# Encoder block with MoE on one core: routing constants on SyncE, last scatters inside the expert block, expert biases laid out by the host

## The chip, the cores and the metric

The kernel runs on one NeuronCore of one Trainium2 chip. The metric is the device time of one execution in microseconds; lower is better. The time before is the median of three runs, 2403.13 us (2403.08 to 2403.88).

## What is computed

One layer of an encoder on 1024 tokens of width 1024 plus 16 learned meta tokens, all in float32. Cut to what matters here:

```
h = concat(meta_tokens, x)
proj = rms_norm(h, attn_norm_g) @ w_in
y_a = windowed_gqa(...)            # 8 heads, +-128 tokens, sink logit, ALiBi
y_b = latent_attention(...)        # 8 heads, dense
h = h + concat(y_a, y_b) @ w_out
m = rms_norm(h, ffn_norm_g)
logits = m @ router_w + router_b                     # 32 experts, top 4
top_logit, top_idx = top_k(logits, 4); gate = softmax(top_logit)
# for each (token, expert) chosen:
g = m @ w_gate[e] + b_gate[e]; u = m @ w_up[e] + b_up[e]
y += gate * (clamped_swiglu(g, u) @ w_down[e] + b_down[e])
out = h + y, meta tokens dropped
```

## The kernel before

Three stages follow each other, each a block of five engine programs, written out by hand with semaphores. A block ends when all five engines have come to its end; each engine drains first, and the next block starts for all at once.

**`project`** makes the queries, keys and values. The change doesn't touch it.

**`attend`** (lines 552 to 1021 and TensorE's part to 1196) goes through 8 tiles of 128 tokens. A tile has 12 steps (`UNITS`: 8 dense heads, 4 pairs of windowed heads), a step `n` is tile `t` and place `i` in it, and each engine has its own loop over the steps. Step by step TensorE makes scores, VectorE the negated row maxima, ScalarE the exponentials, and TensorE transposes and sums. The output projection of a tile (line 1161) comes at step 3 of the tile after it, and its routing (`norm`, `choose`, `slots`) two tiles after it, so that the router's weights are first used in the third tile's steps. VectorE's program begins (lines 928 to 933) with a wait for the band bias and the sinks (`const_in`), two memsets, a wait for all ten routing constants (`route_in`, 160), line 932, which multiplies the router's weights by the norm's gains, and `take_meta(0)` (lines 885 and 886). The ten constants are issued by ScalarE, ahead of everything else that it does there (lines 787 and 793): the gains `g_ffn` as 1024 single numbers, `router_w` in 1024 rows of 32 numbers, and eight small arrays. SyncE loads the band bias, the sinks, `v_meta`, two tiles of `x` and `w_out`, and then stores each tile's sum (line 759) and normalized rows (line 750). GpSimd scatters for each tile, in four indirect DMAs of 128 pairs (token, gate), into the slot table (`scatter` at line 776), after VectorE's `slots` has set the pairs. At its end SyncE waits for all stores and GpSimd for all scatters. VectorE's last step (line 1021) writes `owner_i`, which says which expert is worked on in which turn.

**`experts`** has 32 turns, one expert each, with 130 to 176 token slots for the 15 fullest and 128 for the others. Three queues matter:

- SyncE loads `masks` and then, turn by turn, six weight chunks of 2 MB (gate and up, each in two halves with rows of 2 KB, then down in two halves with rows of 4 KB) into a ring of nine (line 1333). From the tenth chunk on it waits until TensorE has freed a place. Between the chunks come the down biases (lines 1350 and 1356).
- GpSimd clears `x_rows`, waits for `masks`, and fetches turns 0 and 1: a load of the turn's part of the slot table (lines 1393 and 1397), then a gather of these tokens' rows (lines 1401 and 1407). After each turn it adds the results into the output with an indirect DMA.
- ScalarE loads the gate and up biases, 32 rows of 4 KB each (line 1489), and four small arrays for the plan of left-over tokens (`plan_in`, line 1492).

TensorE transposes the biases (line 1715), VectorE copies them into `biasT` (line 1610) and works out the plan (`plan_left`, from line 1582), with four small matmuls of TensorE in it (lines 1719 to 1723). Behind these on TensorE stand the transposes of turn 0's tokens (line 1649), and behind the plan on VectorE the copies of these (line 1572). Then TensorE's `gate_up(0)` (line 1679) starts; it also waits for the plan's end (`left_ready`).

```
sp.dma_start(dst, src.rearrange("one (k p) n -> p (one k) n", p=P)).then_inc(w_here[s], 16)   # 1333
act.dma_start(bias_rows[:, i, :], io[name]).then_inc(bias_in, 16)                             # 1489
```

Of the kernel before, what the change touches and what calls it, by code (L numbers as in the profile page):

```python
# [24 lines left out]
P = 128  # L25
# [519 lines left out]


def window(t):

    return (P if t == 0 else 0), (BAND - P if t == TILES - 1 else BAND)


def attend(nc, io, keep):
# [7 lines left out]
    with ExitStack() as ctx:  # L560
# [49 lines left out]
        slot_f = m.sb("slot_f", [P, TOPK])  # L610
        slot_i = m.sb("slot_i", [P, 2, TOPK], U32)
        pair = m.sb("pair", [P, 2, TOPK, 2], I32)
        key_row = m.sb("key_row", [E, E])
# [38 lines left out]
        router_set = m.sem("router_set")  # L652
        sum_out = [m.sem(f"sum_out{i}") for i in range(2)]
        rows_out = m.sem("rows_out")
        squared = m.sem("squared")
# [8 lines left out]
        ranked = m.sem("ranked")  # L664
        slots_ready = m.sem("slots_ready")
        scattered = [m.sem(f"scattered{i}") for i in range(2)]
        placed = m.sem("placed")
# [59 lines left out]
        with nc.Block() as block:  # L727

            @block.sync
            def _(sp):  # L730
                sp.dma_start(band_bias[:], io["band_bias"]).then_inc(const_in, 16)
                sp.dma_start(sink[:], io["swa_sink"][0].partition_broadcast(P)).then_inc(const_in, 16)
                sp.wait_ge(v_meta_zero, 1)
                for h in range(MLA_HEADS):
                    sp.dma_start(v_meta[h * META:(h + 1) * META, h, :], mla_v[0:META, MT, h, :]).then_inc(v_meta_in, 16)

                def load(t):
                    sp.dma_start(resid[:, t % 2, :], io["x"][0, t * P:(t + 1) * P, :]).then_inc(resid_in[t % 2], 16)

                load(0)  # L740
                load(1)
                for g in range(SWA_KV):
                    sp.dma_start(w_out[g * HD:(g + 1) * HD, 0:PAIRS, :],
                                 io["w_out"][0, g * PAIRS * HD:(g + 1) * PAIRS * HD, :].rearrange("(j d) n -> d j n", d=HD))\
                        .then_inc(w_out_in, 16)
                sp.dma_start(w_out[:, PAIRS:DC, :], io["w_out"][0, SWA_HEADS * HD:, :].rearrange("(k p) n -> p k n", p=P))\
                    .then_inc(w_out_in, 16)
                def store_rows(r):
                    sp.wait_ge(h_normed, r + 1)
                    sp.dma_start(io["rows"][r * P:(r + 1) * P, :], normed[:]).then_inc(rows_out, 16)  # L750

                for t in range(TILES):
                    if t >= 1:
                        store_rows(t - 1)
                        if t + 1 < TILES:
                            sp.wait_ge(sum_out[(t - 1) % 2], 16 * ((t + 1) // 2))
                            load(t + 1)
                    sp.wait_ge(attn_added, t + 1)
                    sp.dma_start(io["acc"][t * P:(t + 1) * P, :], resid[:, t % 2, :]).then_inc(sum_out[t % 2], 16)
                store_rows(TILES - 1)  # L760
                for b in range(2):
                    sp.wait_ge(sum_out[b], 16 * (TILES // 2))
                sp.wait_ge(rows_out, 16 * TILES)

            @block.gpsimd
            def _(pool):
# [5 lines left out]
                pool.wait_ge(y_zeroed, 32)  # L772
                for r in range(TILES):
                    pool.wait_ge(slots_ready, r + 1)
                    for k in range(TOPK):
                        pool.indirect_dma_start(  # L776
                            out=io["table"],
                            out_offset=bass.IndirectOffsetOnAxis(ap=slot_i[:, r % 2, k:k + 1], axis=0),
                            in_=pair[:, r % 2, k, :], in_offset=None,
                            bounds_check=E * CAP - 1, oob_is_err=False).then_inc(scattered[r % 2], 16)  # L780
                for b in range(2):
                    pool.wait_ge(scattered[b], 16 * TOPK * (TILES // 2))

            @block.scalar
            def _(act):
                with nc.allow_non_contiguous_dma(reason="a gain per partition, 4 KiB in all"):
                    act.dma_start(keep["g_ffn"][:], io["ffn_norm_g"][0].rearrange("(k p) -> p k", p=P)).then_inc(route_in, 16)
                for dst, src in ((w_router[:], io["router_w"][0].rearrange("(k p) n -> p k n", p=P)),
                                 (b_router[:], io["router_b"][0].partition_broadcast(P)),
                                 (tri[:], io["tri"]), (expert_no[:], io["expert_no"]), (rev_no[:], io["rev_no"]),  # L790
                                 (base_no[:], io["base_no"]), (expert_col[:], io["expert_col"]),
                                 (rev_col[:], io["rev_col"]), (token_no[:], io["token_no"])):
                    act.dma_start(dst, src).then_inc(route_in, 16)

                def copy_T(key, out, src):
# [80 lines left out]
            def _(dve):  # L876
# [51 lines left out]
                dve.wait_ge(const_in, 32)  # L928
                v.memset(ones[:], 1.0)
                v.memset(earlier[:], 0.0)  # L930
                dve.wait_ge(route_in, 160)
                v.tensor_tensor(w_router[:], w_router[:], spread(keep["g_ffn"][:], E), ALU.mult).then_inc(router_set, 1)
                take_meta(0)
                for n in range(STEPS):
# [67 lines left out]
                    if i == 9 and t < TILES:  # L1002
                        dve.wait_ge(exp_done, t * UNITS + MLA_HEADS)
                        link(v.tensor_tensor(mla_inv[:], real_sum[:], meta_sum[:], ALU.add))
                        v.reciprocal(mla_inv[:], mla_inv[:]).then_inc(mla_inverse, 1)
                    r = t - 2
                    if i == OUT and r >= 0:
                        norm(r)
# [210 lines left out]
def experts(nc, io, keep):  # L1219
# [7 lines left out]
    with ExitStack() as ctx:  # L1227
# [7 lines left out]
        x_rows = m.sb("x_rows", [P, 2, D])  # L1235
        bias_rows = m.sb("bias_rows", [E, 2, FF])
        biasT = m.sb("biasT", [P, E, 2 * FC])
# [38 lines left out]
        plan_in = m.sem("plan_in")  # L1276
        bias_T = m.sem("bias_T")
        bias_done = m.sem("bias_done")
        blocks_ready = m.sem("blocks_ready")
# [40 lines left out]
        with nc.Block() as block:  # L1320

            @block.sync
            def _(sp):
# [35 lines left out]

                sp.dma_start(masks[:], io["masks"]).then_inc(masks_in, 16)  # L1360
                for at in range(TURNS):
# [24 lines left out]
            def _(pool):  # L1386
                token_last = pool.to_reg(SEQ - 1)
                row_last = pool.to_reg(SEQ + TRASH - 1)
                part_last = [pool.to_reg((SEQ + TRASH) * n - 1) for n in (4, 2)]
                nc.gpsimd.memset(x_rows[:], 0.0).then_inc(x_zero, 1)  # L1390

# [61 lines left out]
                nc.gpsimd.memset(spare[:], 0.0).then_inc(stepped, 1)  # L1453
                pool.wait_ge(masks_in, 16)
                pool.wait_ge(x_zero, 1)
                fetch(0)
                fetch(1)
                for b in range(TURNS):
                    add(b)
                    pool.wait_ge(added, 16 * (b + 1))  # L1460
                    if wide(b):
                        pool.wait_ge(added_b, 16 * (wides(b) + 1))
                    if b + 2 < TURNS:
                        fetch(b + 2)
# [22 lines left out]
            def _(act):  # L1487
                for i, name in enumerate(("b_gate", "b_up")):
                    act.dma_start(bias_rows[:, i, :], io[name]).then_inc(bias_in, 16)
                for dst, src in ((widths[:], io["widths"][0:E, :]), (block_no[:], io["block_no"]),  # L1490
# [35 lines left out]
            def _(dve):  # L1526
# [76 lines left out]

                link = chain(dve, dve_own)
                v.memset(hidden[:], 0.0).then_inc(hidden_zero, 1)
                dve.wait_ge(hidden_zero, 1)
                v.memset(ones[:], 1.0)
                dve.wait_ge(bias_T, 1)
                for i, add in enumerate((0.0, 1.0)):
                    last = v.tensor_scalar(biasT[:, :, i * FC:(i + 1) * FC].rearrange("p e f -> p f e"),  # L1610
                                           ya_bank[:, 0, i * FC * E:(i + 1) * FC * E].rearrange("p (f e) -> p f e", e=E),
                                           add, None, ALU.add)
                link(last)
                plan_left()
# [26 lines left out]
            def _(pe):  # L1641
# [68 lines left out]

                pe.wait_ge(bias_in, 32)
                for i in range(2):
                    for f in range(FC):
                        c = (i * FC + f) * E
                        last = nc.tensor.transpose(ya_bank[:, 0, c:c + E], bias_rows[:, i, f * P:(f + 1) * P], ident[0:E, 0:E])
                last.then_inc(bias_T, 1)
                pe.wait_ge(plan_in, 64)
# [28 lines left out]
def program(nc, io):  # L1746
    with ExitStack() as ctx:
# [6 lines left out]
            "placing": m.sb("placing", [E, E]),  # L1754
            "owner_i": m.sb("owner_i", [P, TURNS], I32),
        }
        with nc.Block() as block:
# [98 lines left out]
```

## Time and profile before

| | |
|---|---|
| median of three runs | 2403.13 us (2403.08 to 2403.88) |
| the profiled execution's own time | 2413.96 us |
| its span | 2412.2 us |
| TensorE matmul busy | 2273.2 us, 94% |
| VectorE, ScalarE, GpSimd busy | 32%, 19%, 9% |
| DMA queue of SyncE (q1) | 181888 packets, 449.27 MB |
| DMA queue of GpSimd (q0) | 16080 packets, 38.27 MB |
| DMA queue of ScalarE (q10) | 6640 packets, 2.31 MB |

The page cuts the span into 40 slices of about 60.3 us and gives each engine's busy share in tenths. The timeline gives instructions in order of time, with the idle time ahead of one and who ended it in brackets. In the timeline and the lists PE is TensorE, PEld its weight load, DVE is VectorE, ACT ScalarE, POOL GpSimd and SP SyncE; a q behind the name is the engine's own instruction queue, as for the issue of a DMA.

### The profile page before, as it was taken

To read this page: it belongs to the slowest core of one execution; us is meant where nothing else is said; L and a number is where in the kernel's file an instruction comes from. 1 tells how busy PE (TensorE), PEld (TensorE's weight loads), DVE (VectorE), ACT (ScalarE), POOL (GpSimd) and SP (SyncE) were. 2 spreads that over 40 slices of the span, in tenths; PEclk is the share of its full clock that TensorE was granted. 3 is DMA by queue.
4 is the path that set the end of the run, shared out by engine and by line. 5 is a ranking of instruction groups with operands and counts; after the bars stand their busy time and mean duration, and the time that the engine had idled before them with its cause. 6 is when DMAs were issued, how large, how long until landed. Compare 5 with 4: busy or idle time off the path is not lost.

```text
span 2412.2 us, 36916 instructions
## 1 busy us (share of the span) xinstructions
PE 2273.2 (94%) x15252; PEld 1706.2 (71%) x15252; DVE 778.6 (32%) x2243; ACT 459.0 (19%) x1148; POOL 218.0 (9%) x249
## 2 busy tenths in 40 slices
PE   6999399999999849999999999999999999999997
PEld 3554266666666547788877887788788787887875
DVE  3555244444444422222222222222222222222221
ACT  2333144344444300000000000000010000100000
POOL 0000000000000020111111121111000000000000
PEclk9999599999999959999999999999999999999999
DMA  4000500000000059778887899889989989899881
GB/s 153 24 4 1 159 1 10 27 27 27 27 28 19 27 201 359 249 267 272 293 297 269 291 313 315 282 294 321 341 309 337 346 310 338 313 332 345 308 306 18
DMA packets 204777, 492.25 MB, mean 204 GB/s; under 512 B 17312, under 2 KB 21184, under 8 KB 204432
## 3 DMA queue, kind: packets, MB, share of 16 engines
q1 hardware_dynamic: 181888, 449.27, 50.9%
q0 software_dynamic: 16080, 38.27, 6.9%
q10 hardware_dynamic: 6640, 2.31, 0.4%
q8 instruction: 123, 2.02, 0.3%
q14 instruction: 46, 0.38, 0.0%
HBM read 464.59 MB, written 29.82 MB: 205 GB/s over the span
## 4 chain that ended last, share of the span: by engine, by line
PE 62%; DMA 1%; issue 0%; POOL 0%; DVE 0%; ACT 0%; POOLq 0%; ACTq 0%
PE gu_bank L1679 40%; PE ya_bank L1693 18%; PE yb_bank L1706 3%; PE xa_bank L1649 1%; PE xb_bank L1657 0%; DMA x_rows<-ffn_rows,tab 0%; DMA tab_b<-slot_table 0%; DMA masks<-in_masks 0%; POOL out_y L1433 0%; ACT y_rows L1503 0%; POOLq L1413 0%; DVE y_rows L1561 0%; DVE xT L1577 0%; POOL tab_b L1397 0%; ACTq L1515 0%
## 5 line engine op out<-in xcount | busy, mean ns | idle before, releaser
L1679 PEld LDWEIGHTS gu_bank<-xT,ring 128*128 128x128 f32 x8192 | 965.0, 191 | 15.7 <-issue 15.7
L1679 PE MATMUL gu_bank<-xT,ring 128*128 128x128 f32 (+10 forms) x8192 | 968.5, 281 | 1.0 <-DVE xT L1577 1.0
L1693 PE MATMUL ya_bank<-ring,hidden 128*128 128x512 f32 x1024 | 446.2, 594 | 0.0
L1693 PEld LDWEIGHTS ya_bank<-ring,hidden 128*128 128x128 f32 x1024 | 192.0, 190 | 230.0 <-issue 225.5
L1538 DVE TENSOR_SCALAR g_in<-gu_bank,bias_cur 128x128 f32<-128x128 f32 (+10 forms) x256 | 92.1, 360 | 684.5 <-PE gu_bank L1679 684.5
L1497 ACT ACTIVATE sig<-g_in 128x128 f32<-128x128 f32 (+10 forms) x256 | 81.0, 317 | 876.8 <-DVE g_in L1538 876.8
L1561 DVE TENSOR_TENSOR y_rows<-ya_bank,b_row 128x512 f32<-128x512 f32 x64 | 41.2, 686 | 383.2 <-PE ya_bank L1693 383.2
L484 PE MATMUL proj_bank<-w_in_sb,normT 128*128 128x512 f32 (+3 forms) x432 | 150.0, 501 | 13.7 <-DVE w_in_sb L369 12.9
L1040 PE MATMUL score_bank<-mla_kT,mla_qT 96*128 96x512 f32 x256 | 138.2, 667 | 0.0
L1433 POOL DMA_INDIRECT out_y<-y_rows,tab x32 | 51.8, 1620 | 952.8 <-ACT y_rows L1503 952.8
L1503 ACT ACTIVATE y_rows<-y_rows,tab 128x512 f32<-128x512 f32 x64 | 42.7, 714 | 478.2 <-DVE y_rows L1561 478.2
L484 PEld LDWEIGHTS proj_bank<-w_in_sb,normT 128*128 128x128 f32 (+1 forms) x432 | 70.9, 182 | 82.6 <-issue 79.1
L952 DVE TENSOR_REDUCE real_max<-score_bank 128x1 f32<-128x1024 f32 x64 | 78.3, 1224 | 119.4 <-PE score_bank L1040 119.2
L1161 PE MATMUL score_bank<-w_out_sb,mixedT 128*128 128x512 f32 x256 | 112.0, 595 | 1.6 <-issue 1.6
L797 ACT COPY probsT<-act_bank 128x512 f32<-128x512 f32 (+2 forms) x96 | 51.9, 541 | 247.3 <-PE act_bank L1063 201.4
L1161 PEld LDWEIGHTS score_bank<-w_out_sb,mixedT 128*128 128x128 f32 x256 | 48.0, 190 | 60.4 <-issue 60.4
L1541 DVE TENSOR_SCALAR u_in<-gu_bank,bias_cur 128x128 f32<-128x128 f32 (+10 forms) x256 | 89.8, 351 | 0.0
L1063 PEld LDWEIGHTS act_bank<-ident_sb,probs 128*128 128x128 f32 x256 | 33.3, 150 | 72.0 <-ACT probs L810 47.0
L776 POOL DMA_INDIRECT slot_table<-pair,slot_i x32 | 31.4, 981 | 573.8 <-DVE slot_i L917 566.5
L1550 DVE SCALAR_TENSOR_TENSOR hidden<-u_in,g_sig 128x128 f32<-128x128 f32 (+10 forms) x256 | 76.8, 300 | 8.8
L1040 PEld LDWEIGHTS score_bank<-mla_kT,mla_qT 96*128 96x128 f32 x256 | 47.8, 205 | 44.6 <-issue 44.6
L1063 PE MATMUL act_bank<-ident_sb,probs 128*128 128x128 f32 x256 | 42.4, 291 | 34.6 <-ACT probs L810 34.5
(245 smaller groups left out, 1809.5 us busy)
## 6 DMA issues: line engine op xcount, KB each, us to landing
ring<-in_w_gate SPq DMA_DIRECT2D x64, 2048.0 KB, 13.1
ring<-in_w_up SPq DMA_DIRECT2D x64, 2048.0 KB, 11.1
ring<-in_w_down SPq DMA_DIRECT2D x64, 2048.0 KB, 13.5
b_row<-in_b_down SPq DMA_DIRECT2D x32, 512.0 KB, 10.1
w_in_sb<-in_w_in SPq DMA_DIRECT2D x8, 592.0 KB, 8.9
xt<-in_x SPq DMA_DIRECT2D x8, 512.0 KB, 3.9
resid<-in_x SPq DMA_DIRECT2D x8, 512.0 KB, 4.3
out_y<-resid SPq DMA_DIRECT2D x8, 512.0 KB, 2.6
```

What stands on the lines that cost most here:

```text
L484: last = nc.tensor.matmul(proj_bank[0:n, part, 0:c1 - c0], normT[:, t % 2, k, 0:n], w_in[:, k, c0:c1], start=(k == 0), stop=(k == DC - 1))
L952: link(v.tensor_reduce(real_max[:, n % 2:n % 2 + 1], score_bank[:, j % 2, :], AX.X, ALU.max))
L1040: last = nc.tensor.matmul(bank[:, half * 512:(half + 1) * 512], mla_qT[:, i, cols(t)], mla_kT[:, i, half * 512:(half + 1) * 512], start=Tr ...
L1063: last = nc.tensor.transpose(bank[:, k * P:(k + 1) * P], probs[:, n % 2, (4 * g + k) * P:(4 * g + k + 1) * P], ident[:])
L1161: last = nc.tensor.matmul(score_bank[:, j % 2, half * 512:(half + 1) * 512], mixedT[:, k, :], w_out[:, k, half * 512:(half + 1) * 512], st ...
L1497: nc.scalar.activation(sig[:, f % 2, 0:width], g_in[:, f % 2, 0:width], ACT.Sigmoid, scale=ALPHA)\
L1538: v.tensor_scalar(g_in[:, f % 2, 0:width], gu_bank[:, f % 2, 0:width], bias_cur[:, f:f + 1], LIMIT, ALU.add, ALU.min).then_inc(g_ready, 1)
L1541: v.tensor_scalar(u_in[:, f % 2, 0:width], gu_bank[:, f % 2, 256:256 + width], bias_cur[:, FC + f:FC + f + 1], 1.0 + LIMIT, ALU.add, ALU.min)\
L1550: v.scalar_tensor_tensor(hidden[:, s, 0:width], u_in[:, s % 2, 0:width], 1.0 - LIMIT, g_sig[:, s % 2, 0:width], ALU.max, ALU.mult).then_in ...
L1679: last = nc.tensor.matmul(gu_bank[:, f % 2, i * 256:i * 256 + width], w[:, k, c * P:(c + 1) * P], xT[:, k, 0:width], start=(k == 0), stop= ...
L1693: last = nc.tensor.matmul(ya_bank[:, h, :], hidden[:, k, 0:P], w[:, k % 4, h * 512:(h + 1) * 512], start=(k == 0), stop=(k == FC - 1))
L1706: last = nc.tensor.matmul(yb_bank[j * q:(j + 1) * q, 0:c], hidden[:, k, P:P + q], w[:, k % 4, j * c:(j + 1) * c], start=(k == 0), stop=(k ...
```

## The change

- The ten routing constants are issued by SyncE, behind `w_out`, and no longer by ScalarE. The host lays `ffn_norm_g` out as `g_ffn` (128 rows of 8 numbers), so its load is one row per partition.
- VectorE's two memsets, its wait for `route_in` and line 932 move from ahead of the first step into step `UNITS + 6`, in the second tile.
- The last tile's four scatters, GpSimd's wait for all scatters, and the waits for the stored rows and the stored sums go from the end of the attention block into GpSimd's program of the expert block: scatters and the rows' wait ahead of the first fetch, the sums' wait and the one for `masks` ahead of the first add. The tiles and semaphores that they need are kept over both blocks.
- The host lays `b_gate` and `b_up` out by partition (128 rows of 256 numbers), and ScalarE loads them straight into `biasT`, in which gate and up stand side by side for each expert. `bias_rows`, the 16 transposes and the two copies of VectorE go; what stays is one addition of 1 to the up half.
- `masks` is loaded by ScalarE behind the biases, and not by SyncE ahead of the weights. `x_rows` is cleared by VectorE and not by GpSimd.

```diff
+def scatter_slots(pool, io, keep, r):
+
+    pool.wait_ge(keep["slots_ready"], r + 1)
+    for k in range(TOPK):
+        pool.indirect_dma_start(
+            out=io["table"], out_offset=bass.IndirectOffsetOnAxis(ap=keep["slot_i"][:, r % 2, k:k + 1], axis=0),
+            in_=keep["pair"][:, r % 2, k, :], in_offset=None,
+            bounds_check=E * CAP - 1, oob_is_err=False).then_inc(keep["scattered"][r % 2], 16)
...
+                for dst, src in ((keep["g_ffn"][:], io["g_ffn"]),
+                                 (w_router[:], io["router_w"][0].rearrange("(k p) n -> p k n", p=P)),
+                                 (b_router[:], io["router_b"][0].partition_broadcast(P)),
+                                 (tri[:], io["tri"]), (expert_no[:], io["expert_no"]), (rev_no[:], io["rev_no"]),
+                                 (base_no[:], io["base_no"]), (expert_col[:], io["expert_col"]),
+                                 (rev_col[:], io["rev_col"]), (token_no[:], io["token_no"])):
+                    sp.dma_start(dst, src).then_inc(route_in, 16)
...
                 store_rows(TILES - 1)
-                for b in range(2):
-                    sp.wait_ge(sum_out[b], 16 * (TILES // 2))
-                sp.wait_ge(rows_out, 16 * TILES)
...
-                for r in range(TILES):
...
-                for b in range(2):
-                    pool.wait_ge(scattered[b], 16 * TOPK * (TILES // 2))
+                for r in range(TILES - 1):
+                    scatter_slots(pool, io, keep, r)
...
                 dve.wait_ge(const_in, 32)
-                v.memset(ones[:], 1.0)
-                v.memset(earlier[:], 0.0)
-                dve.wait_ge(route_in, 160)
-                v.tensor_tensor(w_router[:], w_router[:], spread(keep["g_ffn"][:], E), ALU.mult).then_inc(router_set, 1)
                 take_meta(0)
...
+                    if n == UNITS + 6:
+                        v.memset(ones[:], 1.0)
+                        v.memset(earlier[:], 0.0)
+                        dve.wait_ge(route_in, 160)
+                        v.tensor_tensor(w_router[:], w_router[:], spread(keep["g_ffn"][:], E), ALU.mult)\
+                            .then_inc(router_set, 1)
...
-                sp.dma_start(masks[:], io["masks"]).then_inc(masks_in, 16)
...
-                nc.gpsimd.memset(x_rows[:], 0.0).then_inc(x_zero, 1)
...
                 nc.gpsimd.memset(spare[:], 0.0).then_inc(stepped, 1)
-                pool.wait_ge(masks_in, 16)
+                scatter_slots(pool, io, keep, TILES - 1)
+                for b in range(2):
+                    pool.wait_ge(keep["scattered"][b], 16 * TOPK * (TILES // 2))
+                pool.wait_ge(keep["rows_out"], 16 * TILES)
                 pool.wait_ge(x_zero, 1)
                 fetch(0)
                 fetch(1)
+                pool.wait_ge(masks_in, 16)
+                for b in range(2):
+                    pool.wait_ge(keep["sum_out"][b], 16 * (TILES // 2))
...
                 for i, name in enumerate(("b_gate", "b_up")):
-                    act.dma_start(bias_rows[:, i, :], io[name]).then_inc(bias_in, 16)
+                    act.dma_start(biasT[:, :, i * FC:(i + 1) * FC], io[name].rearrange("p (e f) -> p e f", f=FC))\
+                        .then_inc(bias_in, 16)
+                act.dma_start(masks[:], io["masks"]).then_inc(masks_in, 16)
...
+                v.memset(x_rows[:], 0.0).then_inc(x_zero, 1)
...
-                dve.wait_ge(bias_T, 1)
-                for i, add in enumerate((0.0, 1.0)):
...
-                link(last)
+                dve.wait_ge(bias_in, 32)
+                link(v.tensor_scalar(biasT[:, :, FC:2 * FC], biasT[:, :, FC:2 * FC], 1.0, None, ALU.add))
                 plan_left()
...
+    inputs["g_ffn"] = np.asarray(inputs.pop("ffn_norm_g"))[0].reshape(DC, P).T
+    for name in ("b_gate", "b_up"):
+        inputs[name] = np.asarray(inputs[name])[0].reshape(E, FC, P).transpose(2, 0, 1).reshape(P, E * FC)
```

## Rows read from the trace of the kernel before

**Rows 1.** The page, busy tenths in 40 slices: TensorE and its clock.
```profile
PE   6999399999999849999999999999999999999997
PEclk9999599999999959999999999999999999999999
```

**Rows 2.** Windows: stretch, its us, busy us of each engine, clock, DMA share, GB/s.
```profile
935.14:1000.00 64.86, 64.86 (x362) 49.37 (x361) 17.30 (x48) 5.15 (x12) 8.48 (x10) 1.00 0.87 294
```

**Rows 3.** Timeline, attention entry: start us, us, engine, line, operation, [idle before, releaser].
```profile
272.25 0.17 DVE L929 MEMSET ones<- 128x128 f32 x1 [15.18 <-DMA sink<-in_swa_sink]
...
288.35 1.28 ACT L808 ACT_TABLE_LOAD   x1 [30.15 <-issue]
293.64 0.42 DVE L932 TENSOR_TENSOR w_router<-w_router,g_ffn 128x256 f32<-128x256 f32 x1 [21.15 <-DMA token_no<-in_token_no]
293.98 0.28 DVE L885 COPY meta_s<-swa_bank 128x128 f32<-128x128 f32 x1
...
297.62 1.11 PE L1063 MATMUL act_bank<-ident_sb,probs 128*128 128x128 f32 x4 [28.85 <-ACT probs L810]
```

**Rows 4.** Timeline, expert entry.
```profile
859.84 0.18 DVE L1021 CAST owner_i<-mla_bank 128x32 int32<-128x32 f32 x1
...
864.57 0.98 POOL L776 DMA_INDIRECT slot_table<-pair,slot_i  x1 [0.31 <-issue]
870.03 0.33 SPq L1360 DMA_DIRECT2D masks<-in_masks  x1
...
871.41 0.42 SPq L1333 DMA_DIRECT2D ring<-in_w_gate  x1
...
874.05 0.59 POOL L1393 DMA_DIRECT2D tab<-slot_table  x1 [1.95 <-issue]
...
878.54 0.18 DVE L1582 TENSOR_TENSOR picked_e<-placing,widths 32x32 f32<-32x32 f32 x1 [2.27 <-DMA tri_e<-in_tri]
...
882.15 0.63 PE L1723 MATMUL yb_bank<-inside,offset 32*128 32x64 f32 x2
...
889.80 1.97 PE L1649 MATMUL xa_bank<-ident_sb,x_rows 128*128 128x128 f32 x8 [7.02 <-DMA x_rows<-ffn_rows,tab]
...
893.74 11.56 PE L1679 MATMUL gu_bank<-xT,ring 128*128 128x176 f32 x56 [0.96 <-DVE xT L1577]
```

**Rows 5.** Line 727 (block's end): GpSimd's drain, ns min/median/max, start.
```profile
L727 POOLq DRAIN  x1: 2847/2847/2847, 866.9 to 866.9; - x1
```

**Rows 6.** The chain that ended last, expert entry: start us, us, what.
```profile
875.24 6.18 DMA tab_b<-slot_table
...
882.22 7.53 DMA x_rows<-ffn_rows,tab
```

**Rows 7.** Line 1161 (output projection): ns min/median/max, first and last start.
```profile
L1161 PE MATMUL score_bank<-w_out_sb,mixedT x256: 592/592/697, 355.4 to 837.4; 128*128 128x512 f32 x128
```

**Rows 8.** Line 776 (scatters, 830 to 960 us): issue to landing.
```profile
DMA to landing us min/median/max: 2.1/2.1/3.3
```

**Rows 9.** DMA queues, 258 to 300 us: packets, MB, share of 16 engines.
```profile
q10 hardware_dynamic: 3040, 0.29, 6.8%
```

**Rows 10.** DMA queues, 290 to 292 us.
```profile
q10 hardware_dynamic: 1204, 0.18, 52.5%
q1 hardware_dynamic: 67, 0.21, 27.2%
```

**Rows 11.** DMA queues, 274 to 278 us.
```profile
q1 hardware_dynamic: 220, 0.87, 101.9%
q10 hardware_dynamic: 220, 0.00, 6.9%
```

**Rows 12.** DMA queues, 880 to 884 us.
```profile
q1 hardware_dynamic: 753, 1.54, 102.3%
```

**Rows 13.** DMA queues, 870 to 873 us.
```profile
q10 hardware_dynamic: 144, 0.27, 30.1%
q1 hardware_dynamic: 162, 0.07, 13.9%
```

More of the change, by code:

```diff
@@ L610, in attend @@
         slot_f = m.sb("slot_f", [P, TOPK])
-        slot_i = m.sb("slot_i", [P, 2, TOPK], U32)
-        pair = m.sb("pair", [P, 2, TOPK, 2], I32)
+        slot_i, pair = keep["slot_i"], keep["pair"]
         key_row = m.sb("key_row", [E, E])
@@ L652, in attend @@
         router_set = m.sem("router_set")
-        sum_out = [m.sem(f"sum_out{i}") for i in range(2)]
-        rows_out = m.sem("rows_out")
+        sum_out, rows_out = keep["sum_out"], keep["rows_out"]
         squared = m.sem("squared")
@@ L664, in attend @@
         ranked = m.sem("ranked")
-        slots_ready = m.sem("slots_ready")
-        scattered = [m.sem(f"scattered{i}") for i in range(2)]
+        slots_ready, scattered = keep["slots_ready"], keep["scattered"]
         placed = m.sem("placed")
@@ L772, in _ @@
                 pool.wait_ge(y_zeroed, 32)
-                for r in range(TILES):
[L774 to L780, printed above, removed]
-                for b in range(2):
-                    pool.wait_ge(scattered[b], 16 * TOPK * (TILES // 2))
+                for r in range(TILES - 1):
+                    scatter_slots(pool, io, keep, r)
             @block.scalar
             def _(act):
[L786 to L793, printed above, removed]
                 def copy_T(key, out, src):
@@ L1235, in experts @@
         x_rows = m.sb("x_rows", [P, 2, D])
-        bias_rows = m.sb("bias_rows", [E, 2, FF])
         biasT = m.sb("biasT", [P, E, 2 * FC])
@@ L1276, in experts @@
         plan_in = m.sem("plan_in")
-        bias_T = m.sem("bias_T")
-        bias_done = m.sem("bias_done")
         blocks_ready = m.sem("blocks_ready")
@@ L1607, in _ @@
                 v.memset(ones[:], 1.0)
-                dve.wait_ge(bias_T, 1)
-                for i, add in enumerate((0.0, 1.0)):
-                    last = v.tensor_scalar(biasT[:, :, i * FC:(i + 1) * FC].rearrange("p e f -> p f e"),
-                                           ya_bank[:, 0, i * FC * E:(i + 1) * FC * E].rearrange("p (f e) -> p f e", e=E),
-                                           add, None, ALU.add)
-                link(last)
+                dve.wait_ge(bias_in, 32)
+                link(v.tensor_scalar(biasT[:, :, FC:2 * FC], biasT[:, :, FC:2 * FC], 1.0, None, ALU.add))
                 plan_left()
@@ L1709, in down @@
                         last.then_inc(yb_done, 1)
[L1711 to L1716, printed above, removed]
                 pe.wait_ge(plan_in, 64)
@@ L1755, in program @@
             "owner_i": m.sb("owner_i", [P, TURNS], I32),
+            "slot_i": m.sb("slot_i", [P, 2, TOPK], U32),
+            "pair": m.sb("pair", [P, 2, TOPK, 2], I32),
+            "slots_ready": m.sem("slots_ready"),
+            "scattered": [m.sem(f"scattered{i}") for i in range(2)],
+            "sum_out": [m.sem(f"sum_out{i}") for i in range(2)],
+            "rows_out": m.sem("rows_out"),
         }
@@ L1841 @@
     arrays, io = {}, {}
+    inputs = dict(inputs)
+    inputs["g_ffn"] = np.asarray(inputs.pop("ffn_norm_g"))[0].reshape(DC, P).T
+    for name in ("b_gate", "b_up"):
+        inputs[name] = np.asarray(inputs[name])[0].reshape(E, FC, P).transpose(2, 0, 1).reshape(P, E * FC)
     for name, a in {**inputs, **constants()}.items():
         a = np.ascontiguousarray(a)
-        if name in ("w_gate", "w_up", "w_down", "b_gate", "b_up", "b_down"):
+        if name in ("w_gate", "w_up", "w_down", "b_down"):
             a = a[0]
```

## Prediction, made before the changed kernel ran

> **What bounds the kernel now.** I read the page first: the slices show TensorE nearly always busy, except in slice 5 (3 tenths), slice 15 (4 tenths) and the edges [rows 1]. These two holes are the entries of the attention stage and of the expert stage, and the change works on both. From 935 us on TensorE is busy in every microsecond of the stretch read [rows 2], so what delays the first expert matmul delays the end by as much.
>
> Hole one, the timeline of the attention entry [rows 3]. VectorE's first wait (band bias and sinks, 15.18 us) ends at 272.25. Then it stands for 21.1 us on `route_in`, the ten routing constants, of which nothing is used before the routing of tile 0; line 932 runs at 293.64, the first real work (line 885) at 293.98. TensorE waits 28.85 us until 297.62.
>
> Hole two, the timeline of the expert entry [rows 4]. VectorE writes `owner_i` at 859.84; then only GpSimd is late: its last scatter is issued at 864.57, and a 2.85 us drain closes its block [rows 5]. The next block starts at 870.03. The chain then goes over GpSimd: masks, slot table (tab at 874.05, the last piece 6.18 us on its way from 875.24), gather (7.53 us) [rows 6], transposes at 889.80, first gate matmul at 893.74 [rows 4]. Beside it, and hidden, run biases and plan: VectorE starts the plan at 878.54, when `plan_in` has landed.
>
> **Part 1: routing constants off the first tile.** VectorE goes on with line 885 at 272.25 instead of 293.98: 21.7 us. ScalarE's table load, at 288.35 because its own DMA issues blocked it, moves to the block's start, under the same wait. Next late is nothing new: `const_in` stays at 272.25 (the removed ScalarE packets were short, below). The output weights are first used at 355.4 [rows 7], 83 us after that point, and their transfers fill the stretch to 291, where the first queue's packets run out [rows 10]. SyncE gets ten more issues behind them, but its next step is a wait for tile 0's result, after 355.4; the constants land near 295 and the new wait in step 18 comes tens of us later. It queues 0.42 us of line 932 and two short memsets on VectorE, which has idle time there; 0 to 0.7 us. I take -21.5.
>
> **Part 2: an earlier expert block.** Without GpSimd's waits the block ends with VectorE: 860.02 plus the 0.3 us between drain and start makes 860.4, so SyncE, ScalarE and VectorE start 9.6 us earlier. GpSimd hardly gains: its four scatters start where they started before, now inside the block, end issuing at about 866, and land among weight transfers. Alone such a scatter lands in 2.1 us [rows 8]; the slot-table loads beside weights took about 6. So the table is ready at 867 to 872; then 1.5 us of registers: tab goes out at 868.5 to 873.5, taken 872.5, against 874.05. This x chain alone would give a first gate matmul at about 892 (888 to 894), 1.5 us gained. The x_rows memset, now on VectorE, is over long before GpSimd waits for it; masks behind ScalarE's biases are awaited only ahead of the first add.
>
> **Part 3: biases from the host.** Removed: 16 transposes and two copies that were hidden. Added: two loads into `biasT[:, :, 0:8]` and `[:, :, 8:16]`, whose destination is 32 runs of 32 bytes in each of 128 partitions: 4096 runs each, 8192 in all. How runs become packets, the queue count of the attention entry tells [rows 9]: 3040 packets on ScalarE's queue q10 are the 1024 4-byte runs of g_ffn, the 1024 128-byte runs of w_router, 6 x 128 + 2 x 32 rows, and 16 closing packets for each of ten DMAs: 2048 + 832 + 160. One packet per run. And how two queues share: in 274 to 278 q1 moved 220 packets, mostly of 4 KB, and q10 220 of a few bytes [rows 11]. One for one, whatever their size. Alone, q10 is fast: when q1 ran dry (290 to 292) it moved 1204 in 2 us, 52.5% of 32 engine-us, 14 ns each [rows 10]; in the shared stretch 6.9% of 64 over 220 is 20 ns.
>
> So the biases go at the pace of the weight stream. On q10 stand 8192 + 32, masks 144, and the four plan loads 144 + 3 x 48 = 288: 8656 packets. On q1 stand nine chunks until SyncE must wait for TensorE: seven in 2 KB rows (7 x 1040), two in 4 KB rows (2 x 528), b_row 144, two b_more 160: 8640. Practically the same number, so `plan_in` lands when the whole ring of 18.9 MB (19.7 with the rows) is in, though only 4.2 MB are needed to begin. The stream: in 880 to 884 q1 moved 1.54 MB in 4 us, 385 GB/s [rows 12], so 51 us; weight packets began about 1.5 us behind the first ring issue [rows 4, 13], so at 862.9; end 914. GpSimd's gathers share it (two of 0.7 MB: +3.7): 917.6. ScalarE issues first, about 1.2 us ahead of the weights, and at 600 to 1100 packets a us gets some 900 packets ahead, 56 a ring (ring: one queue's lane on one of 16 engines), each 87 ns: -4.9, 912.7. The small packets' own time: 541 a ring, less 56, at 0 to 20 ns beyond their turn, taken 8: +3.9, 916.6; last packet to semaphore about 1: `plan_in` at 917.6.
>
> Behind it nothing changes: from 878.54 to 893.74 before, VectorE's plan, TensorE's four small matmuls, then transposes, which stand behind them on TensorE. Of these 15.2 us the wait for the gather falls away. What is left is the plan's chain of small steps (two round trips to TensorE), which the timeline has as 4.3 us, and the 3.94 us from 889.80 to 893.74 [rows 4]: 8.2. First gate matmul at 925.8, against 893.74: +32.1 (bounds: 20 ns and no lead +44, twice the lead and free packets +23). Everything behind it is TensorE-bound with a full ring, so nothing is won back.
>
> **Sum.** -21.5 + 32.1 = +10.6. On the profiled execution's own time (2413.96; the span is 1.8 shorter) 2424.6. The three timed runs have a median 10.8 below it, and I move them by the same amount: 2403.13 + 10.6 = 2413.7, taken 2414. If part of the profiled execution's extra 10.8 lies in these two holes, gain and loss both shrink.
>
> The Trainium skill, "DMA: Bandwidth & Descriptors", section "Queues, rings and completion order", says that an engine changes queues only at packet boundaries and that a packet holds some 9 to 17 descriptors. By that rule the 8192 runs would be about 630 packets, 39 turns a ring, an estimate of 4 us: the biases would be hidden and the sum would be that of rival 1.
>
> **Rivals.**
> 1. *Faster: the biases cost few turns.* Mechanism: several of the short runs go in one turn, or the packets are counted by the source, where a partition's 256 numbers are one run of 1 KB (128 packets a load); no DMA of the trace has its short runs on the destination side only. For it: that gap. Against it: 220 for 220 with 4-byte runs [rows 11], where the page's rule would have shown about ten times more for q10. It decides once the 8192 runs take fewer than about 250 turns a ring (`plan_in` by 884). Then the x chain sets the start: -21.5 - 1.5 = -23, 2380.
> 2. *Slower still: a short packet is dear.* In 870 to 873 q10's 144 packets took 30.1% of 48 engine-us [rows 13]; 64 are 4 KB rows at about 165 ns, which leaves some 50 ns for each of the 80 others. At 50 ns instead of 8, 485 packets add 20: 2434.
> 3. *Part 1 doesn't give what it says:* something else holds the first tile, such as `v_meta` or the table load. Half of it back would be -11: 2425. The timeline shows nobody else late before 294.
> 4. *No change:* both holes shrink and cancel, 2398 to 2408: a longer lead of q10 (a third of the turns) or a faster stream.
>
> **Chances.** Forecast 0.68 (2405 to 2426), rival 1 0.13, rival 2 0.07, rival 3 0.04, rival 4 0.08. Eight in ten: from rival 4's middle over the forecast to rival 2, 2401 to 2437, which leaves rival 1 and half of rival 4 out. A difference of 0.2%, 4.8 us, is about what can be told from no change here. Faster 0.14, same 0.10, slower 0.76.
>
> **What would show it.** Part 1 is right if VectorE's `take_meta` follows the wait for the sinks at once and TensorE's first transposes come near 276. Part 2: block start at 860.4 less 21.5, near 839. Part 3: q10 and q1 packets in equal numbers for 50 us behind it, VectorE's +1 on `biasT` and then the plan near 896, first gate matmul near 904, while the gather has landed some 35 us before and TensorE stands. It is wrong if q10 is empty within 20 us of the block's start; then the gather ends the wait and the time is about 2380.

## The result: slightly faster, where slower was forecast

The changed kernel takes 2398.11 us (median of 20 runs, 2394.85 to 2405.51) against 2403.22 us before (20 runs, 2395.26 to 2408.57): 5.1 us or 0.2% less, ratio 0.998 with a 95% interval of 0.9971 to 0.9989. The forecast was 2414 and the range 2401 to 2437, so both the sign and the range missed. Its profiled execution took 2405.51 us, its span is 2403.9 us, 8.3 less than before.

The page of the changed kernel, the two rows of busy tenths (before: [rows 1]) and the queue totals (packets, MB, share of 16 engines):

```profile
PE   6999799999999639999999999999999999999997
PEclk9999799999999859999999999999999999999999
q10 hardware_dynamic: 11872, 2.06, 0.5%
```

The first hole is filled from 3 tenths to 7. The second is no smaller, it lies earlier and is deeper: 6 and 3 tenths where 8 and 4 stood. ScalarE's queue q10 carries 11872 packets against 6640, with fewer bytes: 3040 went with the routing constants and 384 with the old bias and plan loads, and 8656 came, as counted in the prediction.

The timeline of the attention entry:

```profile
256.71 0.34 SPq L738 DMA_DIRECT2D band_bias<-in_band_bias  x1
256.72 1.28 ACT L803 ACT_TABLE_LOAD   x1 [0.27 <-PEq L216]
...
271.01 0.29 DVE L880 COPY meta_s<-swa_bank 128x128 f32<-128x128 f32 x1 [15.68 <-DMA sink<-in_swa_sink]
...
274.66 1.11 PE L1060 MATMUL act_bank<-ident_sb,probs 128*128 128x128 f32 x4 [7.79 <-ACT probs L805]
```

TensorE waits 7.79 us where it waited 28.85 [rows 3]; the table load runs at the block's start. The block itself began 1.7 us earlier in this execution (SyncE's first issue, 258.45 before), so of the 23.0 us at line 880 some 21.2 belong to the change.

The timeline of the expert entry (before: [rows 4]):

```profile
835.70 0.19 DVE L1018 CAST owner_i<-mla_bank 128x32 int32<-128x32 f32 x1
836.15 0.61 ACTq L1487 DMA_DIRECT2D biasT<-in_b_gate  x1
836.80 2.42 ACTq L1487 DMA_DIRECT2D biasT<-in_b_up  x1
...
837.56 0.43 SPq L1327 DMA_DIRECT2D ring<-in_w_gate  x1
...
841.00 0.98 POOL L551 DMA_INDIRECT slot_table<-pair,slot_i  x1 [0.30 <-issue]
...
848.35 0.59 POOL L1385 DMA_DIRECT2D tab<-slot_table  x1 [6.37 <-issue]
...
855.40 1.07 POOL L1393 DMA_INDIRECT x_rows<-ffn_rows,tab  x1 [5.34 <-DMA tab_b<-slot_table]
...
873.03 0.29 DVE L1610 TENSOR_SCALAR biasT<-biasT 128x256 f32<-128x256 f32 x1 [32.76 <-DMA biasT<-in_b_up]
877.64 0.18 DVE L1582 TENSOR_TENSOR picked_e<-placing,widths 32x32 f32<-32x32 f32 x1 [4.32 <-DMA tri_e<-in_tri]
...
885.76 40.94 PE L1676 MATMUL gu_bank<-xT,ring 128*128 128x176 f32 x256 [0.96 <-DVE xT L1577]
```

Read it from below. The first gate matmul stands 8.1 us behind the plan's first step, which `tri_e`, the last load on q10, released; VectorE had waited 32.76 us for the biases before. The gather, the bound before, was issued at 855.40; TensorE did not need it until 881.82. So the bound did change as forecast, but 41.5 us behind the block's start and not 57.

Why so early, the queues tell, in 836 to 838, 838 to 840, and 844 to 848 us:

```profile
q10 hardware_dynamic: 422, 0.01, 11.2%
...
q10 hardware_dynamic: 3315, 0.11, 93.1%
q1 hardware_dynamic: 55, 0.11, 34.5%
...
q1 hardware_dynamic: 671, 1.34, 97.6%
q10 hardware_dynamic: 669, 0.02, 11.1%
```

By 840 the short packets had 3,737 of their 8,656 out, and the weights 55: a lead of 3,680, where the prediction took 900. From 840 to 844 q10 moved 544 packets against 680 of q1 and so gave 136 of the lead back; from 844 on it is one for one, 669 to 671. The pace is that of the weights and not one of q10's own: where their rows are 4 KB, in 872 to 876 us, both queues move 379.

```profile
q1 hardware_dynamic: 379, 1.49, 95.0%
q10 hardware_dynamic: 379, 0.07, 9.5%
```

| from, to | before | after | change |
|---|---|---|---|
| start to attention block | 258.45 | 256.71 | -1.7 |
| to the first VectorE work there | 35.5 | 14.3 | -21.2 |
| to `owner_i` | 565.9 | 564.7 | -1.2 |
| to the expert block | 10.2 | 0.45 | -9.7 |
| to the first gate matmul | 23.7 | 49.6 | +25.9 |
| to the end | 1518.5 | 1518.1 | -0.3 |

The sum is -8.2, the difference of the spans (8.3) but for rounding. The first, third and last row are stretches that the change hardly touches; they differ between executions anyway (last section).

### The profile page after: what moved, and what is told of

It is laid out like the page before. It is cut to its first block, busy times and chain, and to the rows that moved or that the text cites. A ratio compares the mean times of both kernels' runs of the same rounds, so it can differ in the third digit from the quotient of the medians.

```text
span 2403.9 us, 36883 instructions
## 1 busy us (share of the span) xinstructions
PE 2267.3 (94%) x15236; PEld 1702.6 (71%) x15236; DVE 779.9 (32%) x2243; ACT 459.1 (19%) x1148; POOL 216.2 (9%) x248
## 3 DMA queue, kind: packets, MB, share of 16 engines
q10 hardware_dynamic: 11872, 2.06, 0.5%
## 4 chain that ended last, share of the span: by engine, by line
PE 63%; ACTq 1%; DMA 1%; DVE 0%; issue 0%; POOL 0%; ACT 0%; POOLq 0%; DVEq 0%
PE gu_bank L1676 40%; PE ya_bank L1690 18%; PE yb_bank L1703 3%; PE xa_bank L1646 1%; ACTq L1489 1%; DMA tri_e<-in_tri 1%; PE xb_bank L1654 0%; ACTq L1487 0%; ACTq L1492 0%; POOL out_y L1425 0%; ACT y_rows L1503 0%; DVE y_rows L1561 0%; PE yb_bank L1713 0%; DVE xT L1577 0%; PE yb_bank L1711 0%
## 5 line engine op out<-in xcount | busy, mean ns | idle before, releaser
L1676 PEld LDWEIGHTS gu_bank<-xT,ring 128*128 128x128 f32 x8192 | 964.6, 191 | 15.7 <-issue 15.7
L1547 DVE TENSOR_TENSOR g_sig<-g_in,sig 128x128 f32<-128x128 f32 (+10 forms) x256 | 74.4, 291 | 0.0
L1079 PE MATMUL mla_bank<-probsT,mla_v 128*64 128x128 f32 x1024 | 71.8, 284 | 0.0
```

The costliest lines, as they stand in the source:

```text
L1547: v.tensor_tensor(g_sig[:, s % 2, 0:width], g_in[:, s % 2, 0:width], sig[:, s % 2, 0:width], ALU.mult).then_inc(g_sig_ready, 1)
L1676: last = nc.tensor.matmul(gu_bank[:, f % 2, i * 256:i * 256 + width], w[:, k, c * P:(c + 1) * P], xT[:, k, 0:width], start=(k == 0), stop= ...
```

## Experiments

Every kernel was timed in five rounds beside the kernel before on the same chip; ratios are to that, with 95% intervals.

### Routing constants alone

The kernel before with part 1 only:

```diff
-                dve.wait_ge(route_in, 160)
-                v.tensor_tensor(w_router[:], w_router[:], spread(keep["g_ffn"][:], E), ALU.mult).then_inc(router_set, 1)
                 take_meta(0)
...
+                    if n == UNITS + 6:
...
+                        dve.wait_ge(route_in, 160)
```

> The kernel before with the routing constants moved alone (SyncE issues them, VectorE waits in the second tile). My theory: hole one gives 21 to 22 us at the first real VectorE work, and nothing behind it takes them back: 2381 to 2383 against 2403 before. Rival: half of it comes back within the attention stage or at the expert entry: 2390 or more.

Measured: 2381.81 us, ratio 0.9901 (0.9883 to 0.9919), 22 us less than the 2403.94 beside it, as expected. Nothing takes it back. Alone, this part of the change is worth more than four times the whole.

### Biases in their old form

The changed kernel with `bias_rows`, the transposes and the two copies again:

```diff
-                    act.dma_start(biasT[:, :, i * FC:(i + 1) * FC], io[name].rearrange("p (e f) -> p e f", f=FC))\
-                        .then_inc(bias_in, 16)
+                    act.dma_start(bias_rows[:, i, :], io[name]).then_inc(bias_in, 16)
```

ScalarE also waits there for the last stored sum, and `spare` is cleared behind the wait for the stored rows, because `bias_rows` shifts the tiles behind it onto memory that these stores read. Neither holds anything: the sum had landed.

> The changed kernel with the biases as in the kernel before (32 rows of 4 KB, transposes on TensorE, copies on VectorE), all else changed. My theory: the 8192 short runs hold the expert entry, so without them the x chain sets the first gate matmul, some 31 us behind the block's start (49.6 in the changed kernel): 19 us faster than the changed kernel, 2379. Rival: the scatters among the weight transfers and the later fetch hold the entry as well, and at most 5 us come back: 2393 or more.

Measured: 2381.26 us, ratio 0.9901 (0.9883 to 0.9919). The biases cost the changed kernel some 17 us by the medians, 19 by the two ratios (0.998 and 0.9901). The gate matmul's line and the gather's:

```profile
833.86 0.18 DVE L1018 CAST owner_i<-mla_bank 128x32 int32<-128x32 f32 x1
...
854.38 1.07 POOL L1396 DMA_INDIRECT x_rows<-ffn_rows,tab  x1 [5.64 <-DMA tab_b<-slot_table]
...
862.23 1.97 PE L1653 MATMUL xa_bank<-ident_sb,x_rows 128*128 128x128 f32 x8 [14.71 <-DMA x_rows<-ffn_rows,tab]
...
866.17 40.45 PE L1683 MATMUL gu_bank<-xT,ring 128*128 128x176 f32 x256 [0.96 <-DVE xT L1580]
```

TensorE waits for the gather again, and the gate matmul comes 32.3 us behind `owner_i`. Before it was 33.9, but in the kernel with part 1 alone, whose expert block is the old one, it was 32.7 (832.57 to 865.22). So where the gather is the bound, the expert block's 9.7 us earlier start brings between 0.3 and 1.6 us; the 1.5 of the prediction lies in that span, but single executions don't show it, and the times of the two kernels can't be told apart.

### Biases in whole rows

The changed kernel; the host lays gate and up of an expert side by side, and one load brings all of `biasT` in rows of 2 KB:

```diff
-                for i, name in enumerate(("b_gate", "b_up")):
-                    act.dma_start(biasT[:, :, i * FC:(i + 1) * FC], io[name].rearrange("p (e f) -> p e f", f=FC))\
-                        .then_inc(bias_in, 16)
+                act.dma_start(biasT[:].rearrange("p e f -> p (e f)"), io["b_both"]).then_inc(bias_in, 16)
```

> The changed kernel with one change of layout: the host puts gate and up of each expert side by side, so one load brings biasT whole in 128 rows of 2 KB instead of 8192 runs of 32 bytes. The same bytes, still no transposes. If the number of runs is the cost: as with the biases in their old form, 2378 to 2380. If it is the bytes, the host's layout or the missing transposes: no change to the changed kernel, 2398.

Measured: 2378.77 us, ratio 0.9893 (0.9876 to 0.991). The same bytes in 128 runs instead of 8192, and the gather is the bound:

```profile
PE xa_bank L1644 <- DMA x_rows<-ffn_rows,tab: 14.5, 1, 14.5
PE yb_bank L1708 <- DVE blocks L1584: 9.9, 1, 9.9
```

(TensorE's waits, 835 to 900 us: who for whom, us in total, times, longest.) It is the number of runs that costs.

### Host-laid biases alone

The kernel before with part 3 only; masks stay on SyncE.

> The kernel before with only the host-laid biases (two loads of 4096 runs of 32 bytes). Masks stand ahead of the weights on SyncE, everything else is as before. My theory: plan_in lands some 41 us behind the block's start and the first gate matmul comes at 49 to 50 us, against 23.7 before: 26 us slower, 2429. Rival: the runs are cheap where nothing else is changed, and the loss belongs to the scatters in the block: within 5 us of before.

Measured: 2429.66 us, ratio 1.0103 (1.0085 to 1.0121), 25.7 us slower. The timeline:

```profile
861.58 0.61 ACTq L1486 DMA_DIRECT2D biasT<-in_b_gate  x1
...
899.10 0.29 DVE L1607 TENSOR_SCALAR biasT<-biasT 128x256 f32<-128x256 f32 x1 [35.55 <-DMA biasT<-in_b_up]
902.04 0.18 DVE L1580 TENSOR_TENSOR picked_e<-placing,widths 32x32 f32<-32x32 f32 x1 [2.65 <-DMA tri_e<-in_tri]
...
910.17 5.33 PE L1673 MATMUL gu_bank<-xT,ring 128*128 128x176 f32 x17 [0.96 <-DVE xT L1575]
```

48.6 us from the block's start to the gate matmul, 23.7 before. The parts don't simply add: 22 less for part 1, 26 more for part 3. What makes 5 less of that is part 2. It was not run alone. It is worth little where the gather is the bound, but most of its 9.7 us where the biases are, because their issue moves with the block: from `owner_i` to the gate matmul it is 58.8 us here (851.37 to 910.17) and 50.1 in the changed kernel (835.70 to 885.76), 8.7 less. -22.1 + 25.7 - 8.7 = -5.1, and -5.1 was measured; that it meets to the tenth is chance, as each term is uncertain by some us.

### No lead for the short packets

The changed kernel; SyncE issues masks ahead of the weights, and ScalarE waits for them ahead of the biases:

```diff
+                sp.dma_start(masks[:], io["masks"]).then_inc(masks_in, 16)
                 for at in range(TURNS):
...
+                act.wait_ge(masks_in, 16)
                 for i, name in enumerate(("b_gate", "b_up")):
```

> The changed kernel in which ScalarE issues its two bias loads only after masks have landed (SyncE issues masks first, then the weights), so the short packets start together with the weight stream and not ahead of it. In the changed kernel q10 got some 3,680 of its 8,656 packets out before the weights flowed, and shared turns one for one from there. My theory: now all 8,512 pay a turn, and the first gate matmul comes 64 to 69 us behind the block's start instead of 49.6: 14 to 20 us slower than the changed kernel, 2412 to 2418. Rival: the short packets were held by something else than turns (generation of descriptors, writes of 32 bytes): only the delay of the issue, 3 us, 2401.

Measured: 2419.08 us, ratio 1.0065 (1.005 to 1.008), 1 us above the upper end of what was expected. The biases are issued 1.6 us behind the block's start (829.29; 3 were expected), together with the weights:

```profile
830.88 0.62 ACTq L1489 DMA_DIRECT2D biasT<-in_b_gate  x1
831.09 0.43 SPq L1327 DMA_DIRECT2D ring<-in_w_gate  x1
...
890.53 0.29 DVE L1611 TENSOR_SCALAR biasT<-biasT 128x256 f32<-128x256 f32 x1 [57.12 <-DMA biasT<-in_b_up]
...
900.44 14.73 PE L1677 MATMUL gu_bank<-xT,ring 128*128 128x176 f32 x78 [0.96 <-DVE xT L1578]
```

1.6 us later at the issue make 21.5 us more at the gate matmul (71.15 behind the block's start, 49.6 in the changed kernel). The queues between 834 and 850 us:

```profile
q1 hardware_dynamic: 2643, 5.35, 94.0%
q10 hardware_dynamic: 2709, 0.09, 11.3%
```

A small lead is left: by 834 q10 had 584 packets out and the weights 32, some 550. That is 3,130 less than in the changed kernel, 196 turns on each engine, which at 95 ns (worked out below) are an estimated 18.6 us; with the later issue 20.2 of the 21.5. It is near the case that the prediction described for the change itself, with 900 packets of lead and 65.4 us to the gate matmul. Of the 5.8 us above that, 1.6 are the later issue and an estimated 2.1 the smaller lead; by the other 2 the sum was too low elsewhere. One thing stays open: from 832.5 to 833.5 us, when only 3 weight packets went, q10 moved only 429 packets, with the engines some 22% busy. What held it there, this run does not show; it was not turns.

### The whole lead

The changed kernel; SyncE waits for the plan's loads, the last on ScalarE's queue, ahead of its first weight load:

```diff
+                sp.wait_ge(plan_in, 64)
                 for at in range(TURNS):
```

> The changed kernel in which SyncE waits for plan_in before the first weight load, so that ScalarE's 8,656 packets have the DMA engines alone. Theory: alone they take about 9 ns of an engine each, 5 us in all, plan_in lands 8 to 10 us behind the block's start, the weights of the first half 12 us after that, and the first gate matmul comes at 27 to 31 us: 2376 to 2380. Rival (cost in the packets themselves): plan_in still lands some 40 us behind the block's start and the weights come later still: 2410 or more.

Measured: 2373.95 us, ratio 0.9882 (0.9864 to 0.99), 24 us less than the changed kernel and 2 us below what was expected, with the same 8,656 packets. In 830 to 834 us of this kernel q10 had the engines almost alone:

```profile
q10 hardware_dynamic: 6283, 0.20, 87.3%
```

9 ns of an engine each (87.3% of 64 engine-us over 6283). The plan's first step runs 8.9 us behind the block's start, and the gate matmul 26.4 us behind it, with the weights the last to come:

```profile
837.87 0.18 DVE L1583 TENSOR_TENSOR picked_e<-placing,widths 32x32 f32<-32x32 f32 x1 [1.76 <-DMA tri_e<-in_tri]
...
839.20 0.43 SPq L1327 DMA_DIRECT2D ring<-in_w_gate  x1
...
855.39 40.06 PE L1677 MATMUL gu_bank<-xT,ring 128*128 128x176 f32 x256 [1.17 <-DMA ring<-in_w_up]
```

The scatters and the table load profit too: the table's load goes out 8.9 us behind the block's start, where it was 12.2. The entry is 23.2 us shorter (49.6 less 26.4), which accounts for the 24 of the medians; the span of this one execution is shorter by 31.6, because its attention stage was short too (last section).

### The band bias awaited where it is read

Whole-row biases, and:

```diff
-                dve.wait_ge(const_in, 32)
                 take_meta(0)
...
                             w0, w1 = window(t)
+                            if n == MLA_HEADS:
+                                dve.wait_ge(const_in, 32)
```

> The kernel with biases in whole rows, and VectorE's wait for band bias and sinks moved from its start to step 8, the first that reads them. Theory: hole one shrinks further, TensorE's first transposes come 7 to 8 us behind the block's start instead of 18: 10 us faster than the whole-row kernel, 2369. Rival: v_meta, the output weights or the band bias are late in their turn and take back 5 us or more: 2374 or more.

Measured: 2369.09 us, ratio 0.9852 (0.9832 to 0.9871), where the whole-row kernel had 0.9893, and once more in the comparison of the last kernel below:

> The kernel with whole-row biases and the wait at step 8 once more, on the same chip as the one whose weights wait for the slot table, to compare the two directly: 2369 on both theories.

Measured there: 2374.29 us, 5 us above the 2369 expected, beside a kernel before that was slower too (2406.06): ratio 0.9863 (0.9837 to 0.9888). Against the whole-row kernel the move brings 7 to 10 us by the ratios; the second interval overlaps that kernel's. VectorE's first work runs at 259.88, 3.6 us behind the block's start and not 14.3 or 15.2, and it now waits for TensorE and no DMA. TensorE's first transposes come 10.4 us behind the block's start (266.65; 7 to 8 were expected), in the whole-row kernel 18.9:

```profile
259.88 0.29 DVE L880 COPY meta_s<-swa_bank 128x128 f32<-128x128 f32 x1 [5.03 <-PE swa_bank L1027]
```

### Weights behind the scatters, and behind the table

Two further holds of SyncE's first weight load in that kernel:

```diff
+                for b in range(2):
+                    sp.wait_ge(keep["scattered"][b], 16 * TOPK * (TILES // 2))
```

> As the kernel with the wait for the band bias at step 8, and SyncE's first weight load waits until the last scatters have landed. Theory: the scatters land about 8 us behind the block's start instead of some 12, the fetch follows, and the first gate matmul comes 2 to 3 us earlier: 2366. Rival: the later weights hold the entry instead, or the fetch loses among them what the scatters won: 2369 or more.

Measured: 2369.18 us, ratio 0.9844 (0.9826 to 0.9863): no gain that can be told; 2366 was expected, and 2369 or more if the hold costs what it wins. The entry is 2.0 us shorter (28.5 us from ScalarE's first issue to the gate matmul, 30.5 without the hold).

```diff
+                sp.wait_ge(tab_in, 16)
```

> As the kernel with whole-row biases and the wait for the band bias at step 8, and SyncE's first weight load waits until the slot-table load of turn 0 has landed, so that only the gather runs beside the weights. Theory: table ready and weights issued 11 to 12 us behind the block's start, first gate matmul at 26 to 27 us as in the kernel whose weights waited for the plan (26.4), where it was 30.5: 4 us off the kernel with the wait at step 8, 2365. Rival: the weights of the first half become the bound and the early turns wait for later chunks, so that the gain is given back: 2368 or more.

Measured: 2366.76 us, ratio 0.9839 (0.9815 to 0.9863), beside 0.9863 of the kernel without the hold on the same chip; the intervals overlap, so whether the hold helps is open. The theory of its entry fell: 28.9 us, not 26 to 27. The gather still took 9.1 us among the weights, and then the weights were late:

```profile
829.59 0.43 SPq L1328 DMA_DIRECT2D ring<-in_w_gate  x1
829.99 1.07 POOL L1395 DMA_INDIRECT x_rows<-ffn_rows,tab  x1 [2.15 <-DMA tab_b<-slot_table]
...
846.47 13.81 PE L1676 MATMUL gu_bank<-xT,ring 128*128 128x176 f32 x76 [4.05 <-DMA ring<-in_w_up]
```

The four kernels from the whole lead on lie 1.2 to 1.6% below the kernel before, and by the same ratios 1.0 to 1.4% below the changed one.

## Why the prediction missed, step by step

- **Part 1, -21.5: right.** 21.2 in the trace, 22 alone. Nothing held the first tile but the wait for band bias and sinks, which the prediction had left in the sum, so rival 3 is out.
- **Part 2: right in its steps, its small gain not shown.** The block starts 0.45 us behind `owner_i` (0.56 forecast); the table's load goes out 12.2 us behind the block's start, 12.1 forecast. For the gather chain 1.5 us were forecast, and the runs allow 0.3 to 1.6. In this kernel the gather was not the bound, so the term did not count.
- **Part 3, which queue is the bound: right.** 8,656 packets, one for one with the weights, the plan as the last to land, 8.1 us from there to the gate matmul (8.2 forecast).
- **Part 3, the lead: this is the term that failed.** "ScalarE issues first, about 1.2 us ahead of the weights, and at 600 to 1100 packets a us gets some 900 packets ahead" was 3,680. Both factors were too small.
  - The pace: q10 moved 2,328 packets in the one us from 838 to 839. The 600 a us was the average of a stretch that q1 had 27.2% of [rows 10], not of q10 alone, and the 1100 came from its 14 ns a packet, for packets of some 150 bytes (0.18 MB over 1204). A packet of 32 bytes takes 9 ns on average. Even that gives 1,800 a us on 16 engines; the window counts 129.9% of them, so the packets' times overlap there.
  - The time alone: q10's first packets move at 837.5, the first weight packets at 839.1 and in numbers from 839.4, so it was 1.6 to 1.9 us and not 1.2. The two issues were 1.4 us apart (836.15, 837.56), and the weights then took 1.5 to 1.8 us to come.
  - The size: the lead's error is 2,780 packets, 174 turns on each engine. At 95 ns (16 engines over 671 packets in 4 us) that is an estimated 16.5 us. The plan came 41.5 us behind the block's start and not 57.2: 15.7. So the one term accounts for the miss: 10.6 forecast, less 15.7, is -5.1. That this meets the measured -5.1 to the tenth is luck: stretches that the change doesn't touch differ by 3 us in the two traces, and the run with a small lead shows the rest of the sum some 2 us off.
- The bound that was given for the lead, "twice the lead", was no bound: it was worked out from the estimate and not from a row. Where two streams race, the far bound is that all of the short one gets out first. Here the gate matmul came 71.2 us behind the block's start with a small lead and 26.4 with the whole one, 45 apart; the two bounds for part 3 were 21 apart.
- **Rival 1** (several runs in a turn) is refuted by 669 to 671 and by the run without a lead. The Trainium skill, "DMA: Bandwidth & Descriptors", section "Queues, rings and completion order", has some 9 to 17 descriptors in a packet; in these traces each 32-byte run takes a turn by itself (669 beside 671 rows of 2 KB), and the measurement decides. That an engine changes queues at packet boundaries, as the Trainium skill has it there, agrees with the trace: 379 to 379 and 669 to 671, one turn each. **Rival 2** (50 ns a packet) is refuted by 9 ns. **Rival 4** named what happened, a longer lead, at a third of the turns, for 2398 to 2408 and with a chance of 0.08. It was 43% (3,680 of 8,656), and the 2398.11 lies at that range's edge. The mechanism was in the text and was thought unlikely.

## What to carry to other kernels

A DMA whose one side is cut in short runs pays a turn for each beside a queue of long packets, here 95 ns beside rows of 2 KB instead of 9; lay both sides out whole (128 runs for 8192 brought some 19 us), or let it finish before the long stream starts. A start-up wait belongs where its data are first read: two such moves brought 22 and 7 to 10 us. And when two queues race, work out who has how many packets out before the other's first one lands: that lead set the sign of this change.

## What the hardware showed beyond this

- 1.6 us at the issue of 8,192 short packets were worth 21.5 us at the stage's start, since a packet that misses the free stretch costs a turn of 95 ns, with the 2 KB row that goes between two of them, and not 9.
- The attention stage, from VectorE's first work to `owner_i`, took 564.7 us in the changed kernel and 555.9 in the one with the whole lead, whose program is the same line for line up to there. TensorE's matmuls, 3910 in both, were busy 9.5 us longer, and the granted clock of the stretch was 0.95 of full speed and not 0.97. That is more than the change's effect, so the spans of single executions say nothing about differences of this size. Windows (stretch, us, busy of PE, PEld, DVE, ACT, POOL, clock, DMA, GB/s) of the changed kernel and of the one with the whole lead:

```profile
271.01:835.70 564.69, 534.06 (x3910) 354.56 (x3910) 261.78 (x690) 239.77 (x616) 27.48 (x28) 0.95 0.10 30
```

```profile
272.69:828.54 555.85, 524.53 (x3910) 348.57 (x3910) 261.35 (x690) 239.86 (x616) 27.49 (x28) 0.97 0.10 31
```
